# GpSimd's gathers placed at the sums that free their slots, and VectorE's maskings and norms cut into parts

## The chip, the cores and the metric

The kernel runs on one core of a Trainium2 chip. The metric is the device time of one execution in microseconds, the median of several runs. Before the change the median of 3 runs is 3527.91 us (3517.91 to 3532.53).

## What is computed

One step of a hybrid decoder layer, for a prompt of 1024 tokens and for 8 x 4 sampled tokens. Cut to what matters here:

```python
def layer(x):                                    # prompt: 8 tiles of 128 tokens; sample: 32 tokens over 2048 cached keys
    qa, ka, va, qi, ki, wi, qr, kr, vr, gr = split(rms_norm(x, norm_attn_w) @ w_in)
    sc = sum_h(wi_h * relu(qi_h . ki))           # index scores, causal
    sel = top_k(sc, 256)                         # threshold found by 32 halvings, then a mask with ties
    att = softmax(qa . ka[sel]) @ va[sel]
    ret = silu(gr) * group_norm(retention(qr, kr, vr))
    h = x + concat(att, ret) @ w_out
    n = rms_norm(h, norm_ffn_w)
    eid, gate = product_key_top16(n @ w_q, sub_keys)     # 8 heads x 16 = 128 experts for each token
    y = h + sum_k gate_k * gelu(u[eid_k] . n) * v[eid_k]
    return rms_norm(y, final_norm_w)
```

## The kernel before, in words

**The work.** The prompt's tiles have numbers 0 to 7, the sampled tokens are tile 8. A tile has a *front* (scores, threshold, mask, attention, retention), a *back* (output projection, norm, choice of experts) and its *rows*: for each of 128 slots (32 for tile 8) an indirect gather by GpSimd (POOL) brings one expert's u and v for all 128 partitions, 1 MB, into a ring of eight slots (`ring`, part of `weights`). VectorE (DVE) takes the dot of u with the token's activations, ScalarE (ACT) makes gelu, coefficient and a diagonal matrix of it, and TensorE (PE) adds diagonal x v to the tile's sum in `yacc`. That last step frees the slot. Rows go in pairs: `unit(t, k)` is pair k of tile t (the gather on POOL, the dots on DVE, the small steps on ACT), `sums(t, k)` its two additions on PE. While the rows of tile t run, the back of tile t + 1 and the front of tile t + 2 run in between.

**The order.** Every engine goes through one list, `schedule`, and issues its own part of each entry, in order. `make_schedule` plans that list: a greedy walk over two clocks (DVE and PE) that takes the candidate which can start soonest, and among those within 0.4 us the one with the earliest due time. A front's or back's step has a cost and a due time of its own stream (`Stream`, `front_steps`, `back_steps`); a unit's and a sum's due time is spread evenly over the tile's 400 us. A step that is one entry is never interrupted, since its engine issues it whole.

**What the change touches.** On DVE: `mask` (L1578: the limit, two counts, an equality, a scan over ties, three element-wise steps; for the sample the last five in four quarters), `norm` (mean square and inverse root of `h1`, then the products into `xp`) and `finish` (the same for `ykeep`, the output). On POOL: the order of its list. Between a tile's units there, POOL also gathers the sample's pages: index keys (`swi`, `sscores`), keys (`sscores`, `slogits`, `svalue`, `sout`) and values (`slogits`, `svalue`); such a gather waits until PE and ACT have emptied the buffer that it fills. POOL's queue is in order, and an entry `unit` stands in it where the plan has the *dots* of that pair, so a page's gather stands behind the rows whose dots precede it in the plan, and ahead of rows whose slots may be free long before their dots.

**Names.** `slogits(b, c)` are PE's transposes and logits of sample b, chunk c; `svalue` the sample's weighted values; `sKT` a buffer of transposed keys (L1329 is the transpose that fills it, L1374 the value product, L1363 the turned probabilities); `topk` one of 32 halvings (ACT counts at L2033, DVE moves the limit at L1572); `soften` one head's masking and maximum; `best`, `cand`, `top`, `pick` are steps of the choice of experts.

Of the kernel before, what the change touches and what calls it, by code (L numbers as in the profile page):

```python
# [25 lines left out]
P = 128  # L26
D = 1024
# [157 lines left out]
def freed_later(name):  # L185
# [16 lines left out]
    if kind == "wffn":  # L202
        return ("norm", name[1], 0)
    if kind == "wfin":
        return ("finish", name[1], 0)
# [40 lines left out]
def front_steps(t):  # L246
# [4 lines left out]
    if t < TILES:  # L251
# [15 lines left out]
        steps += [Step("mask", t, 0, "D", 1.8 + 6.6 * w if t >= 2 else 0.6, 0, 0.3)]  # L267
# [6 lines left out]
    else:  # L274
# [17 lines left out]
        steps += [Step("mask", t, 0, "D", 18.0, 0, 0.3)]  # L292
# [15 lines left out]
def back_steps(t):  # L308
# [9 lines left out]
    steps += [Step("norm", t, 0, "D", 7.0, 0, 0.3), Step("pack", t, 0, "", 0, 1, 0.0), Step("nT", t, 0, "P", 3.0, 1, 1.8)]  # L318
# [63 lines left out]
PERIOD, ROW, LATENCY, NEAR = 400.0, 2.62, 3.4, 0.4  # L382
# [4 lines left out]
def make_schedule():  # L387
# [31 lines left out]
    rowed = {}  # L419
# [26 lines left out]
    def candidates():  # L446
        for kind, stream in heads():
# [26 lines left out]
        if t in seeded and (t, k) in weighed:  # L474
            yield "P", weighed[t, k] + 1.0, t * PERIOD + PERIOD * k / units(0), "sums"
        t = len(finished)
        if t in kept and (t + 1 in seeded or t == TILES):
            if t in rowed:
                yield "D", rowed[t], -1e8, "finish"
            elif not blocked(("frow", t, 0)):  # L480
                yield "P", kept[t] - 2.0, -1e8, "frow"

    while len(finished) <= TILES:
# [4 lines left out]
        else:  # L488
# [3 lines left out]
            _, start, _, kind = min(near, key=lambda c: c[2])  # L492
            start = max(clock[on], start)
        if kind in ("front", "back", "project"):
# [10 lines left out]
            if what == "keys":  # L505
                keyed[t] = end
            if what == "mixT":
# [35 lines left out]
        else:  # L543
            t = len(finished)
            s.append(("finish", t, 0))
            listed.add(s[-1])
            clock["D"] = finished[t] = start + 5.0
    return s


def build(nc, x_p, x_s, cache_k, cache_v, cache_ik, state_in, pages, w_in, w_out, w_q, sk, uv,
# [15 lines left out]
    rope_by = [16 * (1 + max(tiles[-1] + 1 - len(EARLY_TILES), 0)) for tiles in PASSES]  # L567
    score_no = {n[1:]: k for k, n in enumerate(n for n in short if n[0] == "score")}
# [11 lines left out]
    with ExitStack() as ctx:  # L580
# [229 lines left out]
        def _(sp):  # L810
# [48 lines left out]
            for what, t, part in schedule:  # L859
# [116 lines left out]
                elif what == "finish":  # L976
# [414 lines left out]
        def _(dve):  # L1391
# [187 lines left out]
            def mask(t, part):  # L1579
# [5 lines left out]
                else:  # L1585
# [4 lines left out]
                    link(V.scalar_tensor_tensor(limit, low, -TINIEST, low, ALU.is_le, ALU.mult))  # L1590
                    link(V.tensor_scalar(limit, limit, sign, -1.0, ALU.mult, ALU.mult))
                    link(V.scalar_tensor_tensor(step, limit, ULP, limit, ALU.mult, ALU.add))
                    link(V.tensor_tensor(low, limit, step, ALU.min))
                    link(V.tensor_tensor(limit, limit, step, ALU.max))
                    link(V.tensor_scalar(compared(t), a, limit, 0.0, ALU.is_ge, ALU.add, accum_out=count))
                    link(V.tensor_scalar(step, count, float(TOPK), CHOSEN, ALU.is_lt, ALU.mult))
                    link(V.scalar_tensor_tensor(limit, limit, step, low, ALU.add, ALU.max))
                    link(V.tensor_scalar(compared(t), a, limit, 0.0, ALU.is_gt, ALU.add, accum_out=count))
                    link(V.tensor_scalar(count, count, -1.0, float(TOPK), ALU.mult, ALU.add))
# [3 lines left out]
                    for c in range(0, N, w):  # L1603
                        x = a[:, c:c + w]
# [3 lines left out]
                        link(V.tensor_tensor_scan(ties, tied, tied, step if c else 0.0, ALU.add, ALU.max))  # L1608
                        link(V.scalar_tensor_tensor(tied, ties, count, tied, ALU.is_gt, ALU.mult))
                        link(V.scalar_tensor_tensor(tied, x, limit, tied, ALU.is_lt, ALU.max))  # L1610
                        ins = V.tensor_scalar(x, tied, -BIG, None, ALU.mult)
                        if c + w < N:
                            link(ins)
# [624 lines left out]
```

## Time and profile before

| | before |
|---|---|
| median of 3 runs | 3527.91 us |
| lowest, highest | 3517.91, 3532.53 us |
| the profiled execution, its span | 3523.75 us, 3521.9 us |
| PE, DVE, ACT, POOL busy | 73%, 65%, 41%, 34% of the span |
| bytes moved, mean | 1279.13 MB, 363 GB/s |
| first and last row gather | 309.5 us, 3493.9 us |

No compute engine is full. The 1056 row gathers of 1 MB move 87% of the bytes, and from about 350 us on the 16 DMA engines are busy nine tenths and more in most slices; the slices with less are the places to look at. Stages can be read by their windows: for each the busy time of the engines, the granted clock, the DMA share and the rate.

### The profile page before, as it was taken

To read this page: it belongs to the slowest core of one execution; us is meant where nothing else is said; L and a number is where in the kernel's file an instruction comes from. 1 tells how busy PE (TensorE), PEld (TensorE's weight loads), DVE (VectorE), ACT (ScalarE), POOL (GpSimd) and SP (SyncE) were. 2 spreads that over 40 slices of the span, in tenths; PEclk is the share of its full clock that TensorE was granted. 3 is DMA by queue.
4 is the path that set the end of the run, shared out by engine and by line. 5 is a ranking of instruction groups with operands and counts; after the bars stand their busy time and mean duration, and the time that the engine had idled before them with its cause. 6 is when DMAs were issued, how large, how long until landed. Compare 5 with 4: busy or idle time off the path is not lost.

```text
span 3521.9 us, 36322 instructions
## 1 busy us (share of the span) xinstructions
PE 2567.4 (73%) x11039; PEld 1250.4 (36%) x11039; DVE 2286.3 (65%) x6398; ACT 1451.4 (41%) x4069; POOL 1213.9 (34%) x1084
## 2 busy tenths in 40 slices
PE   8994766675787865885799965785786765665757
PEld 7872322231344521341355621441432312222312
DVE  4337788668755588578856687568964468443655
ACT  2222445343622245645622346646622583332222
POOL 0002344344433334233423334334433433343443
PEclk9997878987899977898899997898987877788879
DMA  5644999999999999989999999889899887998998
GB/s 186 229 142 203 394 408 420 412 403 410 415 421 410 405 376 422 379 351 421 356 382 405 395 374 420 320 331 421 349 409 373 335 327 287 367 385 366 362 421 334
DMA packets 207347, 1279.13 MB, mean 363 GB/s; under 512 B 26417, under 2 KB 42449, under 8 KB 65425
## 3 DMA queue, kind: packets, MB, share of 16 engines
q0 software_dynamic: 155520, 1128.34, 78.8%
q1 hardware_dynamic: 51632, 148.47, 11.3%
q8 instruction: 89, 1.46, 0.2%
q14 instruction: 106, 0.86, 0.1%
HBM read 1251.14 MB, written 20.72 MB: 361 GB/s over the span
## 4 chain that ended last, share of the span: by engine, by line
DMA 32%; PE 31%; DVE 19%; ACT 8%; issue 5%; POOL 4%; SPq 0%; DVEq 0%; ACTq 0%; POOLq 0%
DMA weights<-in_uv,eid 28%; PE yacc L1216 11%; PE bank L1015 9%; DVE weights L1746 8%; POOL weights L2107 3%; PE bank L1176 3%; PE bank L1134 2%; ACT diag L2018 2%; ACT spare L2033 1%; ACT coef L2012 1%; PE bank L1071 1%; DVE weights L1679 1%; DVE weights L1402 1%; DVE weights L1675 1%; DMA out_ik_s<-spare 1%
## 5 line engine op out<-in xcount | busy, mean ns | idle before, releaser
L2107 POOL DMA_INDIRECT weights<-in_uv,eid x1056 | 1183.5, 1121 | 2129.7 <-PE yacc L1216 1632.8
L1746 DVE CUSTOM_DVE_ANT_0 weights<-weights,xp 128x1024 f32<-128x1024 f32 x1056 | 1272.6, 1223 | 791.2 <-DMA weights<-in_uv,eid 784.0
L1216 PE MATMUL yacc<-weights,diag 128*64 128x512 f32 (+1 forms) x4224 | 1270.6, 722 | 638.9 <-ACT diag L2018 638.6
L1216 PEld LDWEIGHTS yacc<-weights,diag 128*64 128x64 f32 (+1 forms) x4224 | 303.0, 155 | 1434.0 <-ACT diag L2018 928.2
L2008 ACT ACTIVATE gl<-hv 128x2 f32<-128x2 f32 x528 | 106.9, 202 | 1319.4 <-DVE hv L1746 1318.3
L2018 ACT ACTIVATE diag<-main,coef 128x64 f32<-128x64 f32 x1024 | 300.4, 340 | 31.9 <-PE yacc L1216 15.8
L2033 ACT ACTIVATE spare<-kv,cut 128x384 bf16<-128x384 f32 (+6 forms) x224 | 252.8, 1129 | 61.8 <-DVE cut L1573 44.3
L2012 ACT ACTIVATE coef<-gl,gate 128x1 f32<-128x1 f32 x1056 | 253.4, 287 | 17.3
L1015 PE MATMUL bank<-weights 128*128 128x256 f32 (+1 forms) x896 | 195.1, 377 | 1.1 <-DVE xp L1661 1.0
L1015 PEld LDWEIGHTS bank<-weights 128*128 128x128 f32 x896 | 166.9, 194 | 23.6 <-issue 1.7
L1134 PE MATMUL bank<-weights 128*128 128x512 f32 (+1 forms) x288 | 141.7, 627 | 9.9 <-DMA weights<-in_w_out 9.9
L1176 PEld LDWEIGHTS bank<-weights 128*128 128x128 f32 x1152 | 138.5, 200 | 28.2 <-issue 24.3
L1176 PE MATMUL bank<-weights 128*128 128x128 f32 (+1 forms) x1152 | 143.9, 285 | 4.9 <-ACT weights L1984 3.4
L1015 PE MATMUL bank<-Hb,spare 128*128 128x256 f32 (+3 forms) x520 | 115.7, 373 | 8.6 <-DVE xp L1661 8.6
L1679 DVE FIND_INDEX8 weights<-weights 128x8 uint32<-128x128 f32 (+1 forms) x396 | 108.7, 286 | 0.0
L1572 DVE TENSOR_SCALAR cut<-cut 128x1 int32<-128x1 f32 (+1 forms) x217 | 45.3, 209 | 94.6 <-ACT spare L2033 92.9
L1015 PEld LDWEIGHTS bank<-Hb,spare 128*128 128x128 f32 (+1 forms) x520 | 86.8, 180 | 41.6 <-issue 23.2
L1675 DVE MAX8 weights<-weights 128x8 f32<-128x128 f32 (+1 forms) x396 | 95.7, 282 | 8.6 <-ACT weights L1994 7.7
L1086 PEld LDWEIGHTS bank<-kv,mid 128*128 128x128 f32 x576 | 73.5, 200 | 65.6 <-ACT mid L1955 35.1
L1110 PE MATMUL bank<-kv,spare 128*128 128x512 f32 (+3 forms) x192 | 84.3, 552 | 14.8 <-DVE tiny L1624 13.6
L1086 PE MATMUL bank<-kv,mid 128*128 128x64 f32 x576 | 81.1, 288 | 17.1 <-ACT mid L1955 17.0
L1015 PE MATMUL bank<-ahead,spare 128*128 128x256 f32 (+1 forms) x400 | 91.8, 384 | 1.0 <-DVE xp L1661 1.0
(292 smaller groups left out, 2654.2 us busy)
## 6 DMA issues: line engine op xcount, KB each, us to landing
weights<-in_w_out SPq DMA_DIRECT2D x72, 512.0 KB, 11.1
weights<-in_w_in SPq DMA_DIRECT2D x26, 1024.0 KB, 5.0
weights<-in_uv,eid POOLq DMA_INDIRECT x1056, 12.1
Hb<-h_scratch SPq DMA_DIRECT2D x7, 1700.0 KB, 11.1
Hb<-in_w_in SPq DMA_DIRECT2D x22, 512.0 KB, 15.1
ahead<-in_w_in SPq DMA_DIRECT2D x20, 512.0 KB, 13.1
h_scratch<-spare SPq DMA_DIRECT2D x52, 128.0 KB, 11.1
mid<-in_w_in SPq DMA_DIRECT2D x10, 512.0 KB, 10.5
```

The costliest lines, as they stand in the source:

```text
L1015: mm = nc.tensor.matmul(b[0:R, 0:w], xT[t][:, k, 0:R], rhs[k], start=(k == 0), stop=(k == KC - 1))
L1086: mm = nc.tensor.matmul(o[:, g * HD:(g + 1) * HD], mid[:, m % 2, k * P:(k + 1) * P], vall[:, kt, HD * (g % 2):HD * (g % 2) + HD], start=(k ...
L1134: mm = nc.tensor.matmul(b[0:R, :], mixT[:, k, 0:R], wout_sb[i % 4][:, 512 * (k - k2):512 * (k - k2 + 1)], start=(k == 0), stop=(k == KC - 1))
L1176: mm = nc.tensor.matmul(b[:, (h % 4) * R:(h % 4 + 1) * R], wq_sb[:, k, h * P:(h + 1) * P], nT[:, k, 0:R], start=(k == 0), stop=(k == KC - 1))
L1216: mm = nc.tensor.matmul(yacc[p0:p0 + W, 512 * j:512 * (j + 1)], diag[:, n % 4, 0:W], ring[:, n % RING, D + 512 * j:D + 512 * (j + 1)], sta ...
L1675: ins = V.max(vals[:, half], a)
L1679: ins = V.max_index(idxs[:, half], vals[:, half], a)
L1746: ins = V.tensor_tensor_reduce(u, u, xp[:, t % 2, s % 2 if t < TILES else 0, :], 1.0, 0.0, ALU.mult, ALU.add, hv[:, n % RING:n % RING + 1])
L2012: ins = A.activation(coef[:, c + s:c + s + 1], gl[:, c + s:c + s + 1], ACT.Copy, scale=gates[:, g:g + 1])
L2018: A.activation(diag[:, n % 4, 0:W], select[:, 0:W], ACT.Copy, scale=coef[:, n % RING:n % RING + 1]).then_inc(diag_ready, 1)
L2033: A.activation(compared(t), a, ACT.Sign, bias=cut[0:R, 2:3], scale=cut[0:R, 3:4], accum_out=cut[0:R, 0:1]).then_inc(counted, 1)
L2107: pool.indirect_dma_start(dst, None, table, bass.IndirectOffsetOnAxis(ap=ids, axis=0)).then_inc(s, 16)
```

## The change

First, `pool_order` sorts POOL's list anew: a unit stands directly behind the later of the sums that free its slots (eight rows back) and the end of its tile's choice of experts; all other entries stay at their places. Second, `mask` becomes four entries (six for the sample), `norm` three and `finish` two, with planned costs of their own, so that other entries of DVE's list may come between. Third, rules of the planner: `finish` no longer always goes first but has a due time, `nT` (which writes the memory that `ykeep` uses) waits in the plan for the finish of every tile whose sums are copied, and a tile's last sums don't come between an `nT` and the last query product that reads it. `OVERDUE` is 1e9, so the line that uses it never acts. No engine issues one instruction more or less than before.

```diff
-        steps += [Step("mask", t, 0, "D", 1.8 + 6.6 * w if t >= 2 else 0.6, 0, 0.3)]
+            steps += [Step("mask", t, k, "D", (1.5, 0.3, 0.1, 0.1)[k] + (1.1, 1.1, 1.7, 3.0)[k] * w, 0, 0.3) for k in range(4)]
...
-        steps += [Step("mask", t, 0, "D", 18.0, 0, 0.3)]
+        steps += [Step("mask", t, k, "D", 3.5 if k != 1 else 2.6, 0, 0.3) for k in range(6)]
...
-    steps += [Step("norm", t, 0, "D", 7.0, 0, 0.3), Step("pack", t, 0, "", 0, 1, 0.0), Step("nT", t, 0, "P", 3.0, 1, 1.8)]
+    steps += [Step("norm", t, k, "D", (4.4, 1.6, 1.6)[k], 0, 0.3) for k in range(3)]
+    steps += [Step("pack", t, 0, "", 0, 1, 0.0), Step("nT", t, 0, "P", 3.0, 1, 1.8)]
...
+            if what == "nT" and len(kept) > len(finished):
+                continue
...
-        if t in seeded and (t, k) in weighed:
+        if t in seeded and (t, k) in weighed and (k + 1 < units(t) or turned[0] == turned[1]):
...
-        if t in kept and (t + 1 in seeded or t == TILES):
+        if t in kept and (t + 1 in seeded or t + 1 not in chosen):
             if t in rowed:
                 yield "D", rowed[t], -1e8, "finish"
+            elif t not in scaled:
+                yield "D", kept[t], (t + 1.15) * PERIOD, "finish"
...
+def pool_order(schedule):
+    summed, picked, base = {}, {}, 0
+    for i, (what, t, part) in enumerate(schedule):
+        if what == "sums":
+            for n in range(SLOTS * t + PAIR * part, SLOTS * t + PAIR * (part + 1)):
+                summed[n] = i
+        elif what == "pick":
+            picked[t] = i
+        elif what in ("piece", "keep", "rotate") and PASS[t] == EARLY - 1:
+            base = i
+    keyed, last = [], base
+    for i, (what, t, part) in enumerate(schedule):
+        if what == "unit":
+            n = SLOTS * t + PAIR * (part + 1) - 1 - RING
+            last = max(last, picked[t], summed.get(n, 0))
+            keyed.append((last, 0, i))
+        else:
+            keyed.append((i, 1, i))
+    return [schedule[i] for _, _, i in sorted(keyed)]
...
-                if t >= 2:
-                    act.wait_ge(y_out, 16 * (t - 1))
+                if copied_out[t]:
+                    act.wait_ge(y_out, 16 * copied_out[t])
...
-            for what, t, part in schedule:
+            for what, t, part in pool_order(schedule):
```

**POOL, from the sample's first pages of keys to its second page of values** (`in_uv` are rows, `in_cache_k` and `in_cache_v` pages; a count is of gathers in a row). Before:

```order
L2107 DMA weights<-in_uv,eid 128x2048 x12
L2107 DMA kv<-in_cache_k,gi 128x2048
L2107 DMA Hb<-in_cache_k,gi 128x2048
L2107 DMA weights<-in_uv,eid 128x2048 x10
L2107 DMA kv<-in_cache_k,gi 128x2048
```

After, the same pages:

```order
L2156 DMA weights<-in_uv,eid 128x2048 x10
L2156 DMA kv<-in_cache_k,gi 128x2048
L2156 DMA Hb<-in_cache_k,gi 128x2048
L2156 DMA weights<-in_uv,eid 128x2048 x14
L2156 DMA kv<-in_cache_k,gi 128x2048
```

Counted from the first row, 828 rows stand ahead of the third page of keys before and 834 after: three pairs have moved ahead of it. The other pages have two or three pairs more ahead of them too.

**DVE, the end of tile 6's mask, where tile 4's rows end and tile 5's begin** (L1610 and L1611 are the mask's last two steps, L1420 to L1756 is tile 4's `finish`, L1624 is `soften`, L1746 a dot). Before:

```order
L1610 SCALAR_TENSOR_TENSOR spare<-kv,cut,spare 128x896
L1611 TENSOR_SCALAR kv<-spare 128x896
L1420 BN_STATS tiny<-weights 128x6 x2
L1421 BN_AGGR tiny<-tiny 128x2
L1422 SCALAR_TENSOR_TENSOR tiny<-tiny 128x1
```

After (L1652 and L1653 are the mask's last steps, L1668 and L1674 `soften`, L1793 a dot):

```order
L1640 TENSOR_SCALAR spare,cut<-kv,cut 128x896
L1641 TENSOR_SCALAR cut<-cut 128x1
L1646 TENSOR_SCALAR spare<-kv,cut 128x896
L1649 SCALAR_TENSOR_TENSOR spare<-spare 128x896
L1651 SCALAR_TENSOR_TENSOR spare<-spare,cut 128x896
L1652 SCALAR_TENSOR_TENSOR spare<-kv,cut,spare 128x896
L1653 TENSOR_SCALAR kv<-spare 128x896
L1668 ISA spare,tiny<-bank,kv 128x512
L1668 ISA tiny 128x1
L1668 ISA spare,tiny<-bank,kv 128x384
L1674 TENSOR_SCALAR nmx<-tiny 128x1
L1793 ISA weights,hv<-weights,xp 128x1024
```

The finish has left this place (it stands three pairs later); the mask's four parts still follow each other with no dot between.

**DVE, the sample's mask, where two of its quarters meet** (one quarter ends with L1611 and the next begins with L1605; after, with L1653 and L1646). Before:

```order
L1610 SCALAR_TENSOR_TENSOR spare<-kv,cut,spare 32x520
L1611 TENSOR_SCALAR kv<-spare 32x520
L1605 TENSOR_SCALAR spare<-kv,cut 32x520
L1607 COPY cut<-spare 32x1
L1608 SCALAR_TENSOR_TENSOR spare<-spare,cut 32x520
```

After:

```order
L1652 SCALAR_TENSOR_TENSOR spare<-kv,cut,spare 32x520
L1653 TENSOR_SCALAR kv<-spare 32x520
L1646 TENSOR_SCALAR spare<-kv,cut 32x520
L1648 COPY cut<-spare 32x1
L1649 SCALAR_TENSOR_TENSOR spare<-spare,cut 32x520
```

Nothing has moved in between: the six parts stand in one piece. The same holds for the masks of tiles 4, 5 and 7; those of tiles 2 and 3 have one and two pairs of dots inside, and the norms of tiles 1 to 5 and 7 have dots between their parts, those of tile 6 and of the sample none.

## Rows read from the trace of the kernel before

**Rows 1.** The page: the DMA engines' busy tenths in 40 slices; row gathers' landing.

```profile
DMA  5644999999999999989999999889899887998998
...
weights<-in_uv,eid POOLq DMA_INDIRECT x1056, 12.1
```

**Rows 2.** Windows: length, PE, PEld, DVE, ACT, POOL busy, clock, DMA share, GB/s.

```profile
760.00:1380.00 620.00, 452.65 (x1830) 207.30 (x1830) 442.89 (x1252) 250.21 (x771) 242.79 (x217) 0.86 1.00 409
...
2773.00:2914.00 141.00, 89.86 (x302) 26.44 (x298) 85.74 (x318) 114.91 (x207) 51.68 (x45) 0.79 0.82 332
2914.00:2950.00 36.00, 14.88 (x34) 4.76 (x34) 34.16 (x89) 5.05 (x16) 4.67 (x6) 0.62 0.44 184
2950.00:2966.00 16.00, 12.54 (x75) 7.18 (x75) 12.60 (x20) 9.30 (x23) 7.18 (x5) 0.89 0.60 215
2966.00:3050.00 84.00, 49.58 (x230) 20.55 (x226) 40.27 (x60) 19.51 (x68) 32.26 (x32) 0.82 0.95 384
3050.00:3200.00 150.00, 102.97 (x417) 41.11 (x419) 68.28 (x131) 52.72 (x159) 58.26 (x55) 0.83 0.95 389
```

**Rows 3.** POOL's timeline at five pages: start, duration, gather, idle before and releaser.

```profile
2792.74 3.83 POOL L2107 DMA_INDIRECT kv<-in_cache_k,gi  x1 [11.58 <-PE bank L1329]
...
2830.09 1.16 POOL L2107 DMA_INDIRECT Hb<-in_cache_k,gi  x1 [13.76 <-PE bank L1329]
...
2866.33 0.94 POOL L2107 DMA_INDIRECT kv<-in_cache_v,gi  x1 [15.61 <-PE bank L1329]
...
2959.58 1.86 POOL L2107 DMA_INDIRECT spare<-in_cache_v,gi  x1 [7.90 <-PE bank L1363]
...
3020.11 1.49 POOL L2107 DMA_INDIRECT Hb<-in_cache_k,gi  x1 [15.98 <-PE bank L1374]
```

**Rows 4.** Groups of 2773 to 2914 us: ACT's counts, DVE's dots; busy, mean ns, idle.

```profile
L2033 ACT ACTIVATE spare<-kv,cut 32x2080 bf16<-32x2080 f32 x32 | 67.7, 2116 | 3.1 <-DVE cut L1573 1.9 <-DVE cut L1569 0.7
...
L1746 DVE CUSTOM_DVE_ANT_0 weights<-weights,xp 128x1024 f32<-128x1024 f32 x42 | 49.9, 1213 | 18.3 <-DMA weights<-in_uv,eid 18.2
```

**Rows 5.** Pages and their use: POOL's and PE's timelines, landings of keys and values.

```profile
2970.16 1.54 POOL L2107 DMA_INDIRECT kv<-in_cache_v,gi  x1 [0.30 <-issue]
...
2999.76 1.84 POOL L2107 DMA_INDIRECT kv<-in_cache_k,gi  x1 [1.61 <-PE bank L1374]
...
2995.65 3.84 PE L1374 MATMUL bank<-kv,Hb 128*32 128x128 f32 x32
...
3021.96 0.66 PE L1329 MATMUL bank<-main,kv 128*128 128x128 f32 x4
...
DMA to landing us min/median/max: 5.7/7.4/17.3
...
DMA to landing us min/median/max: 5.9/7.9/17.0
```

**Rows 6.** DVE's timeline around tile 6's mask; windows at three of DVE's long runs.

```profile
2189.96 0.08 DVE L1746 DVE_READ_ACCUMULATOR2_ANT hv<- 128x1 f32 x1
...
2202.91 1.42 DVE L1420 BATCH_NORM_STATS2 tiny<-weights 128x6 f32<-128x512 f32 x2
...
2207.56 1.41 DVE L1756 SCALAR_TENSOR_TENSOR weights<-weights,tiny,bank 128x512 f32<-128x512 f32 x2
...
2210.33 1.23 DVE L1746 CUSTOM_DVE_ANT_0 weights<-weights,xp 128x1024 f32<-128x1024 f32 x1
...
2196.00:2226.00 30.00, 18.89 (x95) 11.71 (x94) 27.97 (x66) 15.32 (x31) 5.40 (x4) 0.77 0.56 225
2462.00:2486.00 24.00, 13.73 (x65) 7.88 (x66) 23.53 (x68) 15.01 (x30) 3.37 (x4) 0.86 0.63 251
...
1500.00:1520.00 20.00, 15.48 (x56) 7.85 (x54) 11.64 (x30) 4.58 (x12) 4.50 (x5) 0.95 0.81 303
```

**Rows 7.** PE's longest wait for a DMA, and the window around its end.

```profile
PE bank L1123 <- DMA Hb<-a_scratch: 17.4, 1, 17.4
...
3226.00:3250.00 24.00, 8.14 (x26) 2.88 (x27) 7.40 (x12) 5.84 (x25) 3.99 (x5) 0.57 0.60 226
```

More of the change, by code:

```diff
@@ L202, in freed_later @@
     if kind == "wffn":
-        return ("norm", name[1], 0)
+        return ("norm", name[1], 2)
     if kind == "wfin":
-        return ("finish", name[1], 0)
+        return ("finish", name[1], 1)
     return None
@@ L491, in make_schedule @@
             near = [c for c in choice if c[0] == on and max(clock[on], c[1]) <= first[on] + NEAR]
-            _, start, _, kind = min(near, key=lambda c: c[2])
+            late = [c for c in near if c[3] in ("unit", "sums") and clock[on] - c[1] >= OVERDUE]
+            _, start, _, kind = min(late or near, key=lambda c: c[2])
             start = max(clock[on], start)
@@ L506, in make_schedule @@
                 keyed[t] = end
+            turned[0] += what == "nT"
+            turned[1] += (what, part) == ("peerq", 3)
             if what == "mixT":
@@ L544, in make_schedule @@
             t = len(finished)
-            s.append(("finish", t, 0))
+            s.append(("finish", t, int(t in scaled)))
             listed.add(s[-1])
-            clock["D"] = finished[t] = start + 5.0
-    return s
+            if t in scaled:
+                clock["D"] = finished[t] = start + 1.6
+            else:
+                clock["D"] = scaled[t] = start + 4.4
+    return s
+def pool_order(schedule):
[14 more added lines that the diff above has]
+            keyed.append((last, 0, i))
+        else:
+            keyed.append((i, 1, i))
+    return [schedule[i] for _, _, i in sorted(keyed)]
 def build(nc, x_p, x_s, cache_k, cache_v, cache_ik, state_in, pages, w_in, w_out, w_q, sk, uv,
@@ L567, in build @@
     rope_by = [16 * (1 + max(tiles[-1] + 1 - len(EARLY_TILES), 0)) for tiles in PASSES]
+    copied_out = {e[1]: sum(o[0] == "ycopy" for o in schedule[:k]) for k, e in enumerate(schedule) if e[0] == "nT"}
     score_no = {n[1:]: k for k, n in enumerate(n for n in short if n[0] == "score")}
@@ L975, in _ @@
                             sp.dma_start(xp[NS * q:NS * (q + 1), t % 2, 0, :], xp[0:NS, t % 2, 0, :]).then_inc(packed, 16)
-                elif what == "finish":
+                elif what == "finish" and part:
                     copied(sp, ("wfin", t, 1))
@@ L1589, in mask @@
                     limit, count, step = cut[0:R, 6:7], cut[0:R, 7:8], cut[0:R, 8:9]
[L1590 to L1599, printed above, removed]
                     N = (t + 1) * P if t < TILES else SL
@@ L1611, in mask @@
                         ins = V.tensor_scalar(x, tied, -BIG, None, ALU.mult)
-                        if c + w < N:
+                    if part < (5 if t == SAMPLE else 3):
+                        if t == SAMPLE:
                             link(ins)
+                        return
                     ins.then_inc(mask_ready, 1)
```

56 lines of the change are left out of this document (39 added, 17 removed).

## The prediction, made before the changed kernel ran

> **What bounds the kernel now.** I read the DMA slices first. From the fifth slice on the DMA engines are nearly always nine tenths busy or more [rows 1], and in the window of tiles 0 and 1 the share is 1.00 [rows 2]: there rows arrive as fast as DMA brings them, and no reordering of engines can help. So the kernel's time is its bytes plus the holes in DMA's work, and only the holes can be won. A hole opens when the ring of eight rows runs dry: POOL can't issue because no slot is free, or because something else stands at the head of its queue. I then went to the slices below nine and asked of each which of the two it is.
>
> The largest stretch is the sample's stage, 2773 to 3200 us, in five windows [rows 2]. Idle DMA time is length x (1 - share): 141 x 0.18 = 25.4 us, 36 x 0.56 = 20.2, 16 x 0.40 = 6.4, 84 x 0.05 = 4.2 and 150 x 0.05 = 7.5. The reader is to see in [rows 3] why: POOL stands idle for 11.58, 13.76, 15.61, 7.90 and 15.98 us ahead of single page gathers that wait for PE, and the rows behind them can't pass. The 20.2 us of the second window are another thing, DVE's: the sample's mask holds the dots up for over 20 us.
>
> The second kind of hole belongs to DVE's long runs. At tile 6's mask the last dot ends at 2190.04 and the next begins at 2210.33, 20.3 us without a dot, and the window there has a DMA share of 0.56, 13.2 us idle [rows 6]. At tile 7's mask it is 24 x 0.37 = 8.9 us, at the scores and norm around 1510 us 20 x 0.19 = 3.8 us [rows 6].
>
> **The change, part by part.** *Instructions.* None is added or taken away on any engine, so all of it is order.
>
> *POOL's order in the counting stage (2773 to 2914).* Three pairs now stand ahead of each page gather that stood ahead of them. While POOL waits for a page's buffer, those rows are already under way, and the three waits of 11.58, 13.76 and 15.61 us [rows 3] no longer hold rows up. What is late next? ACT: it is busy 114.9 of the 141 us [rows 2], 67.7 of that in the counts of the sample's threshold [rows 4], and DMA itself needs 141 x 0.82 = 115.6 us. Both floors lie about 25 us below. What the late rows really cost shows on DVE: it waits 18.2 us for rows in this stage [rows 4]. So the gain lies between 4 us (ACT, in order, fills at once) and 18 to 25 us. With ACT at nine tenths the stage would take 114.9 / 0.9 = 127.7, a gain of 13. I take 12.
>
> *POOL's order after the mask.* In the window 2950 to 2966 the share is 0.60 [rows 2] because the value page sits at the head for 7.90 us [rows 3] while the mask's slots have come free. Three pairs pass it now: 5 of the 6.4 us. From 2966 to 3200 some 11.7 us are idle in all; I take half, 6, since part of it is PE's and ACT's own latency.
>
> *What it costs: the pages come later.* Each gather now stands behind two or three pairs more. At a row every 2.5 us (1.05 MB at 409 GB/s, [rows 2]) six rows are 15 us of DMA. Before, a key page issued at 2999.76 lands within at most 17.3 us and is used at 3021.96; a value page issued at 2970.16 is used at 2995.65 [rows 5], also with at most 17.0 us to land: some 5 to 9 us in hand in the worst case, 14 to 17 with the median landings of 7.4 and 7.9. So PE will wait at some of the seven pages that are used soon after their issue (six of values, the fifth of keys). While PE waits, the ring's rows are still in flight behind and ahead of the page, so DMA works on. The nearest row for such a wait is the one of 17.4 us, with 24 x 0.40 = 9.6 us of idle DMA around it [rows 7]; waits of under 10 us should cost far less. I take 4 us for all seven, between 0 and 7 x 9.6 = 67.
>
> On this the Trainium skill, "DMA: Bandwidth & Descriptors", section "Queues, rings and completion order", says that the descriptors of one ring are consumed in the order of the ring, so a page issued behind six rows would begin after them. That speaks against this change; the trace agrees so far that rows, issued in long trains, land after 12.1 us [rows 1] and pages, issued into an emptied queue, after 7.4 to 7.9 [rows 5]. By that rule in its full strength every one of the seven pages would be late, which is the second rival below.
>
> *DVE: finish leaves tile 6's mask.* The finish took from 2202.91 to 2208.97 [rows 6], 6.1 of the 20.3 us. Without it the run is 14.2 us, near that of tile 7's mask before, which left 8.9 us idle where this one left 13.2 [rows 6]: a gain of 4.
>
> *DVE: masks cut.* As the order shows, the parts of the masks of tiles 4 to 7 and of the sample still stand in one piece; the planner gives the late front precedence over dots as before. So the 20.2 us at the sample's mask stay, but for the last step ahead of the next dot (+1). At tile 7's mask the run even grows: the `cand` of tile 6 and one `topk` now stand between the last dot and the mask. About 2 us (estimate: two element-wise operations of 512 elements take 1.41, [rows 6], and `cand`'s are a little larger), and since that run is past what the ring covers, -2.
>
> *DVE: norms and finishes cut.* Before tile 2's rows end the share is 1.00, so nothing is won there. Tile 4's norm loses its last third from a run that left 3.8 us idle [rows 6]: +2. Tile 7's retention gets its third part into one run with the second: -2 (a run of about 9 us against 6.5). The rest is at nothing: the ring's rows, eight of 2.5 us, cover a run under 10 us; where that cover is gone, a cut of 3 us is worth 3.
>
> *The planner's rules* for `nT` and `finish` change no wait of ACT's: the count of outputs that `nT` waits for is the same for each tile. Tile 7's and 8's list from the second softmax of the sample on is the same but for the finish.
>
> *The sum.* 12 + 5 + 6 - 4 + 4 + 1 - 2 + 2 - 2 = 22 us. From the profiled execution's 3523.75 us: 3502. The median of the three runs lies 4.2 us above that execution, so the same gain on the median gives 3506. I take 3505.
>
> **The rivals.** *Everything idle is won.* DMA reaches a share of 1.00 in the four windows without the mask: 25.4 + 6.4 + 11.7 = 43.5, and DVE's terms at +3: about 3480. For it: tiles 0 and 1 run at 1.00 with the same loop. Against it: ACT's 82% in the counting stage.
>
> *The pages become the bound, and the kernel is slower.* Its place is PE: `svalue` and the first `slogits` of the second half wait for pages that land behind six rows, the sums queued behind them on PE free no slots, and the ring drains. Price: 9.6 us each as in [rows 7], seven times 67, against a gain of 26 without the page waits: 3528 - 26 + 67 = 3569. It decides from about 26 / 7 = 3.7 us of idle DMA a page on, that is waits of some 10 us or more. Against it: the rows in flight outlast such waits, 8 x 2.5 = 20 us.
>
> *The change doesn't do what it says.* For the masks this is already read from the order and is in the sum. The rival is that POOL's part is empty as well: ACT's in-order counts hold the counting stage, rows come early and wait. Then 4 + 3 + 3 - 4 + 3 = 9 us are left: 3518.
>
> **How the numbers follow.** Forecast (about 3505, its own range 3494 to 3516): 0.55. Everything won (3480): 0.20. POOL's part empty (3518): 0.16. Pages the bound (up to 3569): 0.09. Half a percent, about what a measurement of this kernel can tell from no change, is 17.6 us, so faster means under 3510 and slower over 3545. The forecast gives 0.40 to faster and 0.15 to the same; with the rivals: faster 0.60, same 0.32, slower 0.08 (a little of the pages' case ends within the bound). The range from 3478 to 3527 leaves out the pages' case and half of the tails: about 2 in 10.
>
> **What would show it.** Right: POOL's idle time ahead of page gathers stays or grows in single waits, but row gathers stand ahead of it; DMA share in the counting stage at 0.9 or more and the stage at about 129 us with ACT near 90% busy; DVE's waits for rows there well under 18 us; the dot-free run at tile 6's mask at about 14 us. Unchanged: the hole at the sample's mask, about 20 us. Wrong: PE waiting for pages of values or keys by 10 us and more each, with DMA shares under 0.9 around 2990 to 3200; or a counting stage that still takes 141 us; or a start of the rows that has moved from 309.5 us, since the choice of tile 0's experts has the same steps ahead of it and only the order of a few has changed.

## The result, and the profile of the changed kernel

| | before | changed |
|---|---|---|
| median of the runs, us | 3524.30 (3517.91 to 3532.53) | 3475.59 (3468.70 to 3478.32) |
| ratio | | 0.9868, 95% interval 0.985 to 0.9886 |
| span of the profiled execution | 3521.9 | 3474.8 |

The changed kernel is faster by 48.7 us (46.5 by the ratio). The forecast was 3505, a gain of 22; the time lies a little below the range and next to the first rival, "everything idle is won" (3480). The direction and the engine were right, the sizes were too small.

Where the time went is read by the dots of DVE. A pair is two rows, each tile has 64 pairs (the last has 16), and 6.24 is the 25th pair of tile 6. The table gives the time between the ends of two pairs' dots, worked out from the traces; e1 has only POOL's new order, e2 only the rest of the change, and the last column is a second profile of the changed kernel (e13), which shows how far two profiles of one program lie apart.

| stretch | before | e1 | e2 | changed | again |
|---|---|---|---|---|---|
| 0.0 to 4.0 | 1487.2 | 1486.2 | 1486.3 | 1490.0 | 1490.1 |
| 4.0 to 5.0: tile 6's mask | 404.2 | 408.8 | 398.4 | 398.5 | 400.6 |
| 5.0 to 6.0: tile 7's front | 381.1 | 380.1 | 379.8 | 379.4 | 382.6 |
| 6.0 to 6.24: index pages | 165.0 | 160.3 | 168.4 | 158.3 | 160.2 |
| 6.24 to 6.46: counting | 153.8 | 138.7 | 146.5 | 132.9 | 135.8 |
| 6.46 to 7.63: mask, values, tile 8's back | 513.0 | 495.1 | 513.2 | 495.7 | 496.5 |
| 7.63 to 8.15 | 82.0 | 80.6 | 80.6 | 80.7 | 81.3 |

Nearly all of the gain lies in the sample's stage, from the index pages to the end of tile 7. The first pair's dots, where the table begins, end at 325.0 and 326.3 us in the changed kernel's two profiles and at 321.3 before, and the first row gather starts at 312.3 and 313.4 us for 309.5. That is hardly more than two profiles of one program differ there (324.3 and 321.3 for e12 and e14, the same kernel), so whether the start of the rows has moved stays open. The page of the changed kernel has the same picture ahead of it: DMA slices at nine tenths, rows landing as before [rows 1].

```profile
DMA  5644999999999999899899999889899997998898
...
weights<-in_uv,eid POOLq DMA_INDIRECT x1056, 11.8
```

The windows of the changed kernel (length, PE, PEld, DVE, ACT, POOL busy, clock, DMA share, GB/s), in the order of [rows 2]: the saturated stretch, counting, the sample's mask, right behind it, and two further on to tile 7's first 25 pairs:

```profile
760.00:1380.00 620.00, 458.47 (x1904) 214.45 (x1900) 440.31 (x1252) 252.23 (x772) 247.25 (x214) 0.86 1.00 406
...
2762.00:2885.00 123.00, 79.43 (x288) 22.68 (x286) 87.50 (x320) 114.28 (x208) 63.08 (x45) 0.85 0.98 401
2886.00:2922.00 36.00, 15.55 (x36) 5.00 (x34) 34.69 (x90) 5.63 (x15) 5.86 (x7) 0.62 0.40 159
2922.00:2938.00 16.00, 10.80 (x61) 6.86 (x62) 15.72 (x24) 9.59 (x28) 8.76 (x7) 0.89 0.98 374
2938.00:3007.00 69.00, 44.04 (x215) 22.70 (x212) 36.10 (x56) 14.76 (x54) 28.67 (x25) 0.80 0.98 403
3007.00:3155.00 148.00, 110.03 (x453) 42.93 (x453) 71.48 (x135) 57.47 (x174) 63.42 (x58) 0.88 1.01 413
```

The share rose from 0.82, 0.60, 0.95 and 0.95 to 0.98, 0.98, 0.98 and 1.01. The mask's window stayed at 0.40 (0.44 before): that hole is untouched, as forecast. POOL's timeline shows why the others rose, at the pages that answer to [rows 3]; the idle time in brackets ahead of each page is now nothing but issue:

```profile
2788.04 2.85 POOL L2156 DMA_INDIRECT kv<-in_cache_k,gi  x1 [0.30 <-issue]
2817.84 0.94 POOL L2156 DMA_INDIRECT Hb<-in_cache_k,gi  x1 [0.30 <-issue]
2844.62 0.94 POOL L2156 DMA_INDIRECT kv<-in_cache_v,gi  x1 [0.31 <-issue]
2935.16 0.96 POOL L2156 DMA_INDIRECT spare<-in_cache_v,gi  x1 [0.30 <-issue]
...
2991.59 0.94 POOL L2156 DMA_INDIRECT Hb<-in_cache_k,gi  x1 [0.31 <-issue]
```

The two groups of [rows 4], now for 2762 to 2885 us (busy, mean ns, idle ahead and its releaser): ACT's counts are as long as before, and DVE's wait for rows fell from 18.2 to 1.4 us.

```profile
L2082 ACT ACTIVATE spare<-kv,cut 32x2080 bf16<-32x2080 f32 x32 | 67.7, 2115 | 4.1 <-DVE cut L1609 1.9 <-DVE cut L1598 1.1 <-DVE cut L1605 0.7
...
L1793 DVE CUSTOM_DVE_ANT_0 weights<-weights,xp 128x1024 f32<-128x1024 f32 x44 | 51.9, 1210 | 1.5 <-DMA weights<-in_uv,eid 1.4
```

The pages do come later, and PE does wait for them. First PE's waits (us in total, times, longest), then who waited for value pages and their landing, against 5.9/7.9/17.0 in [rows 5]:

```profile
PE bank L1159 <- DMA Hb<-a_scratch: 18.1, 1, 18.1
PE bank L1410 <- DMA kv<-in_cache_v,gi: 17.5, 2, 9.5
...
PE bank L1410 <- DMA spare<-in_cache_v,gi: 10.1, 4, 3.6
...
DMA to landing us min/median/max: 10.4/13.6/20.1
```

Six of the eight value pages made PE wait, 27.6 us together, in stretches whose DMA share is 0.98 to 1.01.

At tile 6's mask, DVE's timeline in the changed kernel and the window around it, to set against [rows 6]: the last dot ends at 2196.76, the next begins at 2211.10, 14.3 us apart (20.3 before, 14.2 forecast), and the idle DMA time fell from 13.2 to 30 x 0.29 = 8.7 us.

```profile
2196.68 0.08 DVE L1793 DVE_READ_ACCUMULATOR2_ANT hv<- 128x1 f32 x1
...
2211.10 1.23 DVE L1793 CUSTOM_DVE_ANT_0 weights<-weights,xp 128x1024 f32<-128x1024 f32 x1
...
2198.00:2228.00 30.00, 22.42 (x94) 11.49 (x96) 27.22 (x71) 20.16 (x37) 6.84 (x7) 0.89 0.71 280
```

### The profile page after: what moved, and what is told of

Read it like the earlier page. It is cut to its first block, busy times and chain, and to the rows that moved or that the text cites. A ratio compares the mean times of both kernels' runs of the same rounds, so it can differ in the third digit from the quotient of the medians.

```text
span 3474.8 us, 36317 instructions
## 1 busy us (share of the span) xinstructions
PE 2552.3 (73%) x11039; PEld 1247.1 (36%) x11039; DVE 2288.0 (66%) x6398; ACT 1448.0 (42%) x4065; POOL 1242.0 (36%) x1084
## 4 chain that ended last, share of the span: by engine, by line
PE 32%; DMA 32%; DVE 19%; ACT 8%; issue 5%; POOL 3%; SPq 0%; DVEq 0%; ACTq 0%; POOLq 0%
DMA weights<-in_uv,eid 27%; PE yacc L1252 12%; PE bank L1051 10%; DVE weights L1793 8%; POOL weights L2156 3%; PE bank L1212 3%; ACT spare L2082 2%; PE bank L1170 2%; ACT diag L2067 2%; DMA weights<-in_w_out 1%; ACT coef L2061 1%; DVE weights L1438 1%; DVE weights L1726 1%; DMA spare<-in_cache_v,gi 1%; DVE weights L1722 1%
## 5 line engine op out<-in xcount | busy, mean ns | idle before, releaser
L2156 POOL DMA_INDIRECT weights<-in_uv,eid x1056 | 1215.3, 1151 | 2198.1 <-PE yacc L1252 1707.0
L1793 DVE CUSTOM_DVE_ANT_0 weights<-weights,xp 128x1024 f32<-128x1024 f32 x1056 | 1273.1, 1224 | 741.4 <-DMA weights<-in_uv,eid 734.7
L2082 ACT ACTIVATE spare<-kv,cut 128x384 bf16<-128x384 f32 (+6 forms) x224 | 252.9, 1129 | 60.9 <-DVE cut L1609 39.7
L1051 PEld LDWEIGHTS bank<-Hb,spare 128*128 128x128 f32 (+1 forms) x520 | 84.3, 175 | 31.3 <-issue 14.2
L1122 PE MATMUL bank<-kv,mid 128*128 128x64 f32 x576 | 81.3, 289 | 13.2 <-ACT mid L2004 13.1
L1137 PE MATMUL bank<-main,spare 128*128 128x128 f32 x288 | 46.5, 293 | 58.8 <-DVE tiny L1668 36.4
## 6 DMA issues: line engine op xcount, KB each, us to landing
weights<-in_uv,eid POOLq DMA_INDIRECT x1056, 11.8
h_scratch<-spare SPq DMA_DIRECT2D x52, 128.0 KB, 13.6
```

The costliest lines, as they stand in the source:

```text
L1051: mm = nc.tensor.matmul(b[0:R, 0:w], xT[t][:, k, 0:R], rhs[k], start=(k == 0), stop=(k == KC - 1))
L1122: mm = nc.tensor.matmul(o[:, g * HD:(g + 1) * HD], mid[:, m % 2, k * P:(k + 1) * P], vall[:, kt, HD * (g % 2):HD * (g % 2) + HD], start=(k ...
L1793: ins = V.tensor_tensor_reduce(u, u, xp[:, t % 2, s % 2 if t < TILES else 0, :], 1.0, 0.0, ALU.mult, ALU.add, hv[:, n % RING:n % RING + 1])
L2082: A.activation(compared(t), a, ACT.Sign, bias=cut[0:R, 2:3], scale=cut[0:R, 3:4], accum_out=cut[0:R, 0:1]).then_inc(counted, 1)
L2156: pool.indirect_dma_start(dst, None, table, bass.IndirectOffsetOnAxis(ap=ids, axis=0)).then_inc(s, 16)
```

## The experiments

Theory: the gain is POOL's order, and each idle stretch of the rows' DMA that it closes is worth its whole length. Rivals: other work (ACT's counts, late pages) takes part of it back; or the cuts carry it.

**e1, POOL's order alone**, on the kernel before, and **e2, the rest of the change alone**.

```diff
-            for what, t, part in schedule:
+            for what, t, part in pool_order(schedule):
```

> The kernel before, with POOL's new order alone; masks, norms, finishes and the planner's rules as before. Theory A (nearly the whole gain of 48.7 us is POOL's order, since the times of the two traces part only from the sample's first page gathers on: tile 5's last dot ends at 2588.8 and 2588.0 us): 3470 to 3485, about 3478. Theory B (the cuts and the planner's rules carry a part, such as the finish that left tile 6's mask, 5.6 us between the starts of tiles 4 and 5): 3490 or more.

> The changed kernel with POOL's list in the plan's order, as before: only the cuts and the planner's rules are left of the change. Theory A: 3518 to 3530, not to be told from before. Theory B: under 3510. In either case the page gathers stand at the head of POOL's queue again, idle for 8 to 16 us each.

e1: 3488.48, ratio 0.9899 (0.988 to 0.9918), 37 us gained. e2: 3516.99, ratio 0.9982 (0.9969 to 0.9996), 6 to 9. Both lie between the theories' numbers. The parts nearly add up (1.01% and 0.18% against 1.32%): POOL's order carries three quarters or more.

**e5 and e6, POOL's order in one stage only.** Rows get their new place only if they stand between the marks.

```diff
+    lo, hi = place["topk", 0], place["mask", 0]      # e6: place["mask", 0], len(schedule)
...
-        if what == "unit":
+        if what == "unit" and lo < i < hi:
```

> The kernel before, with GpSimd's new place for the rows only between the first and the last counting step of the sample (rows that stand there in the plan); all other rows stand as before. Theory A, that each stage gives back its own idle DMA time and no other stage depends on it: the run with the whole POOL part moved this stage by 15, so this one gives 3526 - 15 = 3511 (3507 to 3515). Rival B, that the stage is bound by ScalarE's counting and only wins because rows were already ahead when it began: at most 5 won, 3521 or more.

> The kernel before, with GpSimd's new place only for the rows that stand behind the sample's first mask step in the plan (mask, value pages, tiles 7 and 8). Theory A, gains of stages add: the run with the whole POOL part won 22 from the end of the counting on, so 3526 - 22 = 3504 (3500 to 3508). Rival B, my prediction's sizes (5 after the mask, 6 to 3200, less 4 for late pages): 3519 (3515 to 3522).

e5: 3505.06, ratio 0.9954 (0.9942 to 0.9966), 16 us for theory A's 15 (the median lies 2 below A's range). Its stretch 6.24 to 6.46 takes 135.4 us, 18.4 less than before, and its later stretch 513.7, as before. e6: 3508.06, ratio 0.9964 (0.9951 to 0.9977), 13 us, between A and B. In its profile the stretch from 6.46 to 7.63 takes 496.6 us, 16.4 less, the same as in e1 (495.1) and in the changed kernel. So each stage gives back its own idle time, whatever the others do. What e5 and e6 leave out are the index pages, where e1 has 160.3 for 165.0. No run has the new order there alone, but the profiles part cleanly in 6.0 to 6.24: the four without it (before, e2, e5, e6) take 165.0 to 169.5 us, the thirteen with it 158.0 to 161.5.

**e4, pages earlier.** In the changed kernel, value pages and the two key pages of the second half stand in POOL's order right behind the product that frees their buffer, ahead of the rows.

```diff
+            at = i
+            if what == "svalue":
+                at = place["svalue", (part[0], part[1] - 1)] if part[1] else place["sprobs", (part[0], 4)]
+            elif what == "sout" and part == 0:
+                at = place["svalue", (0, 3)]
-            keyed.append((i, 1, i))
+            keyed.append((at, 1, i))
```

> The changed kernel, with the six value pages and two key pages that are used soon after their issue moved ahead in POOL's list by the pairs that had passed them: each stands directly behind the product that frees its buffer. PE waited 27.6 us in all for the six value pages in the changed kernel. Theory A (these waits are covered, since the ring's rows keep DMA at a share of 0.98 to 1.01 meanwhile): 3470 to 3478, a gain of at most 4 us, while PE's waits vanish. Theory B (the waits hold up the sums and with them the rows): 3450 to 3465.

3478.25, ratio 0.9869 (0.985 to 0.9888): theory A, no difference from the changed kernel. PE's waits for value pages fell from 27.6 us in six to 2.5 us in one. In its profile the stretch 6.46 to 7.63 takes 491.1 us, 5 less than in the two profiles of the changed kernel, but another stretch whose code it shares with them takes 6 more; so late pages cost between 0 and 5 us.

**e7, the finish put back into tile 6's mask**, in two parts as it is. The edit sets the due time of every tile's finish back to at once, not tile 4's alone.

```diff
-                yield "D", kept[t], (t + 1.15) * PERIOD, "finish"
+                yield "D", kept[t], -1e8, "finish"
```

> The changed kernel with the due time of the finishes put back to at once, so that the plan puts finish of tile 4 inside tile 6's mask again, still in two parts. Theory A, that the cuts' gain of 9 is mostly that finish leaving tile 6's mask (8 to 9 in the step from tile 4's pair 32 to tile 5's first): 3476 + 7 = 3483 (3480 to 3487). Rival B, that it comes from the cut norms and maskings, and the place of the finish counts for the 4 of my prediction or less: 3476 to 3479.

3485.43, ratio 0.9899 (0.9879 to 0.9919): the median lies in theory A's range, the profile speaks for less. Windows at tile 6's mask in e2 (finish gone) and in e7 (finish back):

```profile
2196.00:2226.00 30.00, 25.84 (x97) 11.61 (x93) 28.38 (x72) 20.21 (x37) 5.87 (x6) 0.80 0.72 281
```

```profile
2205.00:2235.00 30.00, 22.56 (x94) 12.60 (x95) 28.17 (x65) 16.34 (x31) 4.06 (x6) 0.83 0.55 221
```

The share falls back to 0.55, that of before (0.56). In idle DMA time that is 5 us. By the ratios against 0.9868 it would be 11, but the ratios of one kernel in two batches differ by as much (e12 and e14 below), so that figure shows no size. In the stretch 4.0 to 5.0 the five profiles with the finish in tile 6's mask (before, e1, e5, e6, e7) take 402.9 to 408.8 us and the twelve without it 397.7 to 402.2. e7 itself, at 402.9, is 2 to 4 us above the changed kernel's two, which is rival B's size (the forecast's 4 or less) rather than A's 7.

**e11 and e15, maskings whole and the norms of tiles 0 to 5 whole** again in the plan (e15 is the same kernel beside e13, the changed kernel once more, on one chip).

```diff
-            yield e.on, ready, stream.due[stream.at], kind
+            yield e.on, ready, -1e12 if (what == "mask" or what == "norm" and t < 6) and e.entry[2] else stream.due[stream.at], kind
```

> The changed kernel with the maskings of all tiles and the norms of tiles 0 to 5 planned as whole steps again (their parts follow one another with nothing between); the finish keeps its two parts and its due time. Theory A, that of the cuts only the finish that left tile 6's mask is worth anything: 3476 (3473 to 3479). Rival B, that the cut norms carry some of it: 3481 or more.

> The changed kernel itself once more, beside the two runs of this batch. By its own result 3476 on the chip of the first run; the kernel before has read 3518 to 3526 in the batches, and a kernel's profile came out 15 apart in code that two kernels share, so what counts is its distance to the other two here.

> The kernel of e11 (maskings whole, norms of tiles 0 to 5 whole) beside the changed kernel. Theory A, the cuts of maskings and norms are worth nothing: within 3 of the changed kernel's median. Rival B, they carry what my prediction gave them or more: 4 or more above it.

e11: 3479.62, ratio 0.9893 (0.9868 to 0.9918), unclear by itself. On one chip: e13 3483.87, ratio 0.987 (0.9854 to 0.9887), e15 3481.26, ratio 0.9876 (0.9859 to 0.9892). e15 is 2.6 us below e13, theory A: the cuts that e15 takes away are worth nothing that can be measured.

**e3 and e8, dots inside the maskings.** The plan leaves the maskings in one piece. e3 lets dots and sums that wait 8 us go first, everywhere; e8 lets dots that wait 2 us go between the parts of the sample's mask only (six pairs do).

```diff
-PERIOD, ROW, LATENCY, NEAR, OVERDUE = 400.0, 2.62, 3.4, 0.4, 1e9
+PERIOD, ROW, LATENCY, NEAR, OVERDUE = 400.0, 2.62, 3.4, 0.4, 8.0
...
-            late = [c for c in near if c[3] in ("unit", "sums") and clock[on] - c[1] >= OVERDUE]
+            head = fronts[front].head().entry if front <= TILES else None
+            late = [c for c in near if c[3] == "unit" and head and head[0] == "mask" and head[1] == TILES and head[2] and clock[on] - c[1] >= 2.0]
```

> The changed kernel with OVERDUE at 8 us instead of 1e9, so that the plan lets a dot or a sum go first once it has been ready for 8 us: by the plan four pairs of dots then stand inside the sample's mask and one each inside the masks of tiles 5, 6 and 7. Theory A (the cuts were without effect only because no dot stood between the parts; the ring ran dry for 8.3, 8.9 and 20.7 us at the masks of tiles 6, 7 and 8): 3440 to 3455. Theory B (a dot put ahead only delays the mask and what hangs on it, and the hole moves): 3470 to 3485.

> The changed kernel, where the plan may put dots that wait 2 us or more between the parts of the sample's mask alone; it puts six pairs there (tile 6's pairs 47 to 52), and leaves tiles 2 to 7's masks as they are. Theory A, that the 20 us hole of the rows' DMA there was idle time of the stream, and that the later sample steps have time: 3476 - 17 = 3459 (3453 to 3465). Rival B, that the six pairs only put off the mask, the value pages and so tile 8's queries by as much: the hole closes, but the time comes back before the end, 3472 to 3482.

e3: 3491.79, ratio 0.9909 (0.9889 to 0.9929). e8: 3489.31, ratio 0.9918 (0.9895 to 0.9942). Both take most of the 20 us hole away, and both medians lie above the ranges of either theory: by the ratios e3 is 14 us slower than the changed kernel and e8 18. The pair that stands behind the mask in the changed kernel, 6.47, ends 22 us earlier in e8 (7.7 us after 6.46, for 29.4), but pair 6.53 ends as late as it did (57.8 for 56.9), and the stretch 6.46 to 7.63 takes 503.4 us for 495.7. POOL's longest idle times ahead of gathers in 2880 to 3330 us, changed kernel first, then e8:

```profile
2919.28 0.94 POOL L2156 DMA_INDIRECT weights<-in_uv,eid  x1 [28.11 <-PE yacc L1252]
...
3199.95 0.94 POOL L2156 DMA_INDIRECT weights<-in_uv,eid  x1 [19.63 <-PE yacc L1252]
...
3254.33 0.94 POOL L2156 DMA_INDIRECT weights<-in_uv,eid  x1 [17.96 <-PE yacc L1252]
```

```profile
2937.98 1.44 POOL L2157 DMA_INDIRECT spare<-in_cache_v,gi  x1 [14.34 <-PE bank L1400]
2949.50 2.50 POOL L2157 DMA_INDIRECT weights<-in_uv,eid  x1 [10.09 <-PE yacc L1253]
...
3207.42 0.94 POOL L2157 DMA_INDIRECT weights<-in_uv,eid  x1 [19.16 <-PE yacc L1253]
...
3269.58 0.94 POOL L2157 DMA_INDIRECT weights<-in_uv,eid  x1 [25.43 <-PE yacc L1253]
```

The 28.11 us became 14.34 and 10.09 a little later, and 17.96 at tile 8's queries became 25.43. The hole moved: the sample's softmax, probabilities and values still go ahead of the rows in the plan.

e3's profile has more to it. From 0.0 to 4.0 it takes 1470.5 us, where the sixteen other profiles take 1483.6 to 1496.4, and at 6.0 it is still 13 us ahead of the changed kernel's. It loses that in the counting stage (150.9 us for 132.9 from 6.24 to 6.46) and behind it (503.3 for 495.7). Either letting rows go first pays in the prompt's tiles, or it only puts off the fronts' work until the sample's stage; no run tells which.

**e9, e10, e12, e14: hole by hole.** e9 only makes tile 8's `mixT` (PE's transposes of the mixed rows, ahead of the output projection) later by two pairs; e10 adds that rows which wait 2 us go ahead of every step of the sample from its mask to `mixT`; e12 also puts them between tile 8's four query products; e14 is e12 again beside e13.

```diff
-            steps += [Step("sout", t, g, "D", 0.8, 1, 14.0 if g else 0.3)]
+            steps += [Step("sout", t, g, "D", 0.8, 1, 24.0 if g else 0.3)]
...
-            late = [c for c in near if c[3] in ("unit", "sums") and clock[on] - c[1] >= OVERDUE]
+            head = fronts[front].head().entry if front <= TILES else ("", 0, 0)
+            backing = backs[back].head().entry[:2] if back <= TILES else None      # e12, e14
+            late = [c for c in near if c[3] in ('unit', 'sums') and (head[0] in ('mask', 'smask', 'smasked', 'sexp', 'sprobs', 'svalue', 'sout', 'mixT') and head[1] == TILES or backing == ("peerq", TILES)) and clock[on] - c[1] >= 2.0]
```

> The changed kernel with one number of the plan altered: the lag behind the sample's last value step, 24 in place of 14, so that tile 8's mixT stands two pairs of rows later in TensorE's order and needn't wait 18 us there for the mixed rows' way through DRAM. Theory A, that every hole of the rows' DMA is lost time: the 8 us hole goes and the picks of tile 8 still come ahead of their rows, 3476 - 7 = 3469 (3465 to 3472). Rival B, that the hole moves into the next step of the same chain (tile 8's output product or its queries): 3474 to 3479.

> e9's lag, and dots and sums that wait 2 us or more go ahead of the sample's own steps from its mask to its mixT, not in the mask alone; tile 8's picks come two pairs later than in the changed kernel. Theory A, that e8 lost its gain because the steps behind the mask (its softmax, probabilities and values) stood without rows, so that the hole only moved: now 20 + 8 less some 4 for DVE, which is busy 50 of 52 us at the mask: 3476 - 24 = 3452 (3445 to 3460). Rival B, that the sample's chain itself sets the end once it is put off (tile 8's picks late for its rows): 3470 or more.

> e10, and the rows that wait 2 us or more go between tile 8's four query products too (7 us each on TensorE; in the changed kernel three stand in a row and leave an 8 us hole); tile 8's picks come 7 pairs later than in the changed kernel, 8 pairs ahead of tile 8's first row. Theory A: e10 less 7, 3445 (3438 to 3453). Rival B, picks too late: e10 plus 3 or more.

> The kernel of e12 (rows through the sample's mask, softmax, values and tile 8's queries) beside the changed kernel. Theory A, the idle stretches of the rows' DMA that the change left (21 at the mask, 8 at mixT, 8 at the queries) are lost time, and closing them all pays: 15 to 25 below the changed kernel's median. Rival B, e12 only read low by its chip: within 5 of it.

| | median, us | ratio to before | 6.46 to 7.63, us |
|---|---|---|---|
| changed; again (e13) | 3475.59; 3483.87 | 0.9868; 0.987 | 495.7; 496.5 |
| e9 | 3486.39 | 0.9909 (0.9892 to 0.9925) | 499.3 |
| e10 | 3474.45 | 0.9867 (0.9846 to 0.9889) | 494.6 |
| e12; e14 | 3463.48; 3463.14 | 0.9848 (0.9832 to 0.9865); 0.9816 (0.9802 to 0.9829) | 473.6; 476.2 |

e9's median is 11 above the changed kernel's, over the ranges of either theory; its profile is 14.7 us late already at 6.46, in code that the two share, and the stretch behind it is longer by some 3 us. So no gain: the hole moved, as rival B has it, and the rest of the 11 is not explained. The same rows of POOL, for e9, e10 and e12, show where the idle time went:

```profile
2933.94 0.93 POOL L2156 DMA_INDIRECT weights<-in_uv,eid  x1 [28.13 <-PE yacc L1252]
...
3220.93 0.94 POOL L2156 DMA_INDIRECT weights<-in_uv,eid  x1 [16.80 <-PE yacc L1252]
3282.68 0.94 POOL L2156 DMA_INDIRECT weights<-in_uv,eid  x1 [28.78 <-PE yacc L1252]
```

```profile
3225.90 0.94 POOL L2157 DMA_INDIRECT weights<-in_uv,eid  x1 [17.07 <-PE yacc L1253]
...
3295.04 0.94 POOL L2157 DMA_INDIRECT weights<-in_uv,eid  x1 [31.46 <-PE yacc L1253]
```

```profile
3229.70 0.94 POOL L2158 DMA_INDIRECT weights<-in_uv,eid  x1 [15.85 <-PE yacc L1254]
...
3277.72 0.94 POOL L2158 DMA_INDIRECT weights<-in_uv,eid  x1 [10.65 <-PE yacc L1254]
```

Each closed hole comes back at the next step of the same chain that runs without rows: e9's at the queries (28.78 for 17.96), e10's there too (31.46), where its profile loses all that it won at the mask (23 us ahead of the changed kernel's at pair 7.47, 1 at 7.63). e10's median is in rival B's range, but not for B's cause, picks that come too late: in e12 they come later still by the plan, and e12 is 11 us below e10 in one batch. In e12 POOL's longest idle time behind the mask is 16.41 us, and it wins: on one chip e14 is 20.7 us below e13, as theory A has it, and 64 below the kernel before. That is the version that beats both.

## Why the prediction was partly wrong

| term | forecast, us | measured, us |
|---|---|---|
| counting stage, first to last step | -12 | -16 (e1), -18 (e5), -17 (changed, twice) |
| after the mask to tile 7's end, late pages in it | -5 - 6 - 1 + 4 = -8 | -18 (e1), -16 (e6) |
| index pages | none | -5 (e1), -5 to -7 (changed) |
| finish out of tile 6's mask | -4 | -2 to -4 (e7), -4 to -6 (4.0 to 5.0) |
| tile 4's norm | -2 | lost in the spread of 0.0 to 4.0 (1487.2; 1490.0, 1490.1) |
| tile 7's mask and retention | +2 + 2 = +4 | -2 to +2 |

*Right:* that POOL's order carries the gain and the cut maskings none; the dot-free run at tile 6's mask; the untouched hole at the sample's mask; that the pages land late and DMA works on meanwhile.

*The counting stage was mis-sized by the step "with ACT at nine tenths the stage would take 127.7".* From the first to the last of its steps the stage takes 122.6 us (140.1 before), with ACT busy 114.28 of 123 us, 0.93. ACT's in-order counts didn't hold back rows that were already there; its floor was near, but not reached. This is POOL's order alone: between the same two steps e5 takes 121.6 us and e1 123.8. (From pair 6.24 to 6.46 e1 takes 138.7 us for the changed kernel's 132.9 and 135.8, but the difference lies ahead of the stage: pair 6.24 ends 16.1 us before the first step in e1, 11.5 and 14.1 in the changed kernel.) What the stage gave back is the idle DMA time that closed. The windows from 6.24 to 6.46 before, in e1 and changed:

```profile
2758.82:2912.58 153.76, 98.37 (x359) 31.98 (x358) 89.49 (x324) 117.13 (x216) 57.68 (x49) 0.80 0.84 337
```

```profile
2757.90:2896.57 138.67, 94.21 (x362) 31.06 (x360) 89.16 (x323) 117.31 (x216) 67.69 (x51) 0.83 0.93 374
```

```profile
2751.26:2884.13 132.87, 89.30 (x356) 28.86 (x354) 89.08 (x324) 115.88 (x214) 68.25 (x50) 0.87 0.98 399
```

Idle are 24.6 us before, 9.7 in e1, 6.8 in e5 and 2.7 in the changed kernel: 14.9, 17.8 and 21.9 less, and the stretch is shorter by 15.1, 18.4 and 20.9.

*The later stretch was mis-sized by "I take half".* The idle DMA time of its three windows was 6.4 + 4.2 + 7.5 = 18.1 us, and all of it was won: 16 to 18. What I put down to PE's and ACT's latency was POOL's queue as well: e6 changes nothing else. Over the whole stretch 6.46 to 7.63 the idle time fell from 56.4 to 39.7 us, in e6 as in the changed kernel; what is left is the mask's hole and those behind it.

*The index pages were left out.* I counted no gain there because its slices looked full. The windows from 6.0 to 6.24, before and after, show what a digit of nine hides:

```profile
2594.00:2759.00 165.00, 124.52 (x586) 55.49 (x582) 91.62 (x218) 49.04 (x154) 63.62 (x59) 0.86 0.96 377
```

```profile
2593.00:2751.00 158.00, 120.59 (x582) 53.08 (x578) 92.05 (x217) 50.08 (x155) 64.59 (x58) 0.88 0.98 391
```

165 us at 377 GB/s are 159 at 391, the gain that was measured. Before, POOL waited 18.04 us for DVE ahead of the first index page and 8.49 us for PE ahead of the fifth, and now 0.30 at either:

```profile
2652.42 0.94 POOL L2107 DMA_INDIRECT Hb<-in_cache_ik,gi  x1 [18.04 <-DVE spare L1810]
...
2684.80 0.93 POOL L2107 DMA_INDIRECT Hb<-in_cache_ik,gi  x1 [8.49 <-PE bank L1288]
```

```profile
2651.21 1.25 POOL L2156 DMA_INDIRECT Hb<-in_cache_ik,gi  x1 [0.30 <-issue]
...
2689.64 0.93 POOL L2156 DMA_INDIRECT Hb<-in_cache_ik,gi  x1 [0.30 <-issue]
```

*The late pages, +4, cost between 0 and 5 (e4).* The Trainium skill ("DMA: Bandwidth & Descriptors", section "Queues, rings and completion order") states in its paragraph on the queues of SP and ACT that descriptors are consumed in ring order. The trace agrees with it for POOL's gathers too: value pages now take 13.6 us to land in the median for 7.9, about as long as a row's 11.8. The price that I gave the rule in its full strength, the second rival, didn't come: PE's longest such wait was 9.5 us, and eight rows in flight outlast it (8 x 2.5 = 20 us).

*Tile 7's terms* cost nothing in time that two profiles agree on (379.4 and 382.6 us from 5.0 to 6.0, for 381.1). The dot-free run at tile 7's mask did grow as forecast, from 12.7 to 15.5 us, with the idle DMA time in the 50 us around it at 11.5 us in both profiles for 10.0.

The misses are one error. I discounted idle DMA time for causes that were not shown (ACT's floor, latency, tidy slices), though tiles 0 and 1 ran the same loop at 1.00. The rival that discounted nothing gave 3480, which is near in part by luck: it had 25.4 us for a stage that gave 17, and nothing for the index pages.

## What to carry to other kernels

In a stretch bound by a stream, the gain of closing a hole that has a named cause was, here, the idle time that closed, to within 1 us in the counting stage, and 15 to 22 of the 25 us there closed; don't halve it without a row that shows what holds the rest. Read stages by their GB/s, not by tenths. A hole made by a chain of steps on in-order engines closes only if the stream can pass every step of that chain: in e8 to e10 it moved to the next one, and it paid once the last step let rows through.

## What the runs showed of the hardware

The same 32 query products (128x128 by 128x32) take 3.76 us or 7.0 us, by TensorE's granted clock. In e10 four such groups follow each other, and both halves run at 0.50, the 1.2 GHz level, though PE is busy 13.86 of 13.90 us in each; in e12 a run of sums (16 matmuls of 128x512) stands behind the first group, and the second takes 3.76 at 1.00, the 2.4 GHz level. Two windows of e10, then PE's timeline in e12 and the window of its second group:

```profile
3263.30:3277.20 13.90, 13.86 (x64) 13.73 (x64) 4.94 (x8) 1.27 (x5) 0.28 (x1) 0.50 0.85 308
3277.60:3291.50 13.90, 13.86 (x66) 13.82 (x68) 1.23 (x2) 0.00 (x0) 0.00 (x0) 0.50 0.00 1
```

```profile
3266.81 7.03 PE L1214 MATMUL bank<-weights 128*128 128x32 f32 x32 [3.37 <-ACT weights L2035]
3273.77 5.64 PE L1254 MATMUL yacc<-weights,diag 128*64 128x512 f32 x16
3279.34 3.76 PE L1214 MATMUL bank<-weights 128*128 128x32 f32 x32
...
3279.30:3283.10 3.80, 3.80 (x36) 3.72 (x36) 1.42 (x4) 1.06 (x5) 2.87 (x3) 1.00 1.02 326
```

The four products cost 27.7 us in e10 and 19.5 in e12. So the sums between them freed slots and came with a higher clock behind them; which of the two e12's gain over e10 is owed to, no run separates.

The other surprise is the spread between profiles of one program. The changed kernel's two have spans of 3474.8 and 3487.5 us and medians 8 us apart. Dividing by the kernel before, measured in the same batch, takes part of it out: the ratios of the same kernel in two batches differ by 0.0002 for the changed kernel, by 0.0017 for e11 and e15 and by 0.0032 for e12 and e14 (0.9848 and 0.9816, 11 us), where the 95% intervals don't even overlap. So a difference of under some 11 us between batches shows nothing by itself. Apart from e3, e8 and e9 against the changed kernel (14 to 18 us by the ratios), the sizes above rest on kernels measured in one batch or on stretches of the profiles.
